# A 128 x 128 triangular inverse in a delta rule: 16-wide diagonal blocks on VectorE, three doubling levels on TensorE

**Profile.** The page is one execution under the profiler, slowest core; times in us unless marked ns, Lnnn a source line. Parts: engine busy times, 40 slices in busy tenths (PEclk is TensorE's granted clock), DMA queues, the critical chain, the costliest instruction groups (busy, mean ns, idle before and its releaser), DMA issues.

```text
span 635.4 us, 8376 instructions; the slowest of 8 cores (624.8 to 635.4 us)
## 1 busy us (share of the span) xinstructions
PE 596.0 (94%) x3302; PEld 472.9 (74%) x3302; DVE 370.1 (58%) x578; ACT 265.3 (42%) x491; POOL 26.3 (4%) x25
## 2 busy tenths in 40 slices
PE   2969998999999999989999999999798987999997
PEld 0638887789788888878898789888654444888885
DVE  4746888773535672566667454353450343688885
ACT  3336452533324332433343432134231253878873
POOL 3300007000000000000000000000000000000000
PEclk9979997999999999999999999999898999999999
DMA  7361130105101011031011010022968955599930
GB/s 233 92 196 46 34 100 0 34 2 166 34 2 33 1 35 34 1 99 34 1 35 34 0 34 1 2 67 65 308 256 308 319 204 226 188 336 337 335 128 33
DMA packets 9782, 69.78 MB, mean 110 GB/s; under 512 B 1136, under 2 KB 1392, under 8 KB 6800
## 3 DMA queue, kind: packets, MB, share of 16 engines
q1 hardware_dynamic: 9744, 69.26, 32.5%
HBM read 68.73 MB, written 0.52 MB: 109 GB/s over the span
## 4 chain that ended last, share of the span: by engine, by line
PE 84%; DMA 6%; DVE 5%; issue 2%; ACT 2%; POOL 1%; DVEq 0%; SPq 0%; ACTq 0%; POOLq 0%
PE ps L831 26%; PE ps L802 16%; PE ps L1122 7%; PE ps L1132 7%; PE ps L796 6%; PE ps L1037 4%; DMA x_raw<-xt 3%; PE ps L1056 2%; PE ps L1012 2%; PE ps L1024 2%; PE ps L996 2%; DMA wraw<-wstream 2%; PE ps L933 1%; DMA memT<-memx 1%; PE ps L978 1%
## 5 line engine op out<-in xcount | busy, mean ns | idle before, releaser
L831 PE MATMUL ps<-x_hi,w_hi 128*128 128x512 f32 x256 | 110.2, 431 | 1.9 <-DVE w_lo L1590 1.9
L831 PE MATMUL ps<-x_hi,w_lo 128*128 128x512 f32 x256 | 101.8, 398 | 0.0
L831 PE MATMUL ps<-x_lo,w_hi 128*128 128x512 f32 x256 | 101.5, 396 | 0.0
L1816 DVE TENSOR_TENSOR part_lo<-block,part_hi 128x1024 fp32r<-128x1024 f32 x64 | 74.7, 1220 | 18.2 <-ACT part_hi L1426 18.2
L1426 ACT CAST part_hi<-block 128x1024 fp32r<-128x1024 f32 x64 | 62.9, 1045 | 3.7 <-PE ps L1122 3.7
L831 PEld LDWEIGHTS ps<-x_hi,w_hi 128*128 128x128 f32 x256 | 49.4, 193 | 10.4 <-DVE w_lo L1590 2.2
L831 PEld LDWEIGHTS ps<-x_hi,w_lo 128*128 128x128 f32 x256 | 48.9, 191 | 11.1
L831 PEld LDWEIGHTS ps<-x_lo,w_hi 128*128 128x128 f32 x256 | 49.4, 193 | 7.7 <-issue 0.2
L1160 ACT COPY tmT<-ps 128x512 f32<-128x512 f32 x40 | 23.3, 584 | 72.1 <-PE ps L796 71.9
L802 PEld LDWEIGHTS ps<-tm,ltT 128*128 128x128 f32 x384 | 48.3, 194 | 3.0 <-ACT tmT L1160 1.3
L802 PEld LDWEIGHTS ps<-lt_t,tmT 128*128 128x128 f32 x384 | 48.1, 195 | 2.5 <-DVE lt_t L1631 0.6
(11 more groups left out here) (276 smaller groups left out, 1021.8 us busy)
## 6 DMA issues: line engine op xcount, KB each, us to landing
block<-wblocks SPq DMA_DIRECT2D x22, 2048.0 KB, 12.7
wraw<-wstream SPq DMA_DIRECT2D x28, 512.0 KB, 4.0
x_raw<-xt SPq DMA_DIRECT2D x8, 512.0 KB, 5.5
x_sq<-memtok SPq DMA_DIRECT2D x2, 512.0 KB, 5.0
memT<-memx SPq DMA_DIRECT2D x1, 1024.0 KB, 7.4
cst<-consts SPq DMA_DIRECT2D x1, 708.0 KB, 11.9
x_own<-x_mine SPq DMA_DIRECT2D x1, 512.0 KB, 21.9
out<-sq_t SPq DMA_DIRECT2D x2, 256.0 KB, 2.1
```

The lines of the kernel that those rows point to most:

```text
L831: op = mm(bank(bank_of(last)), w[:, k, :], r[:, k, halves[h]], start=(k == 0 and a == 0), stop=(k == KT - 1 and a == 2))
L1816: tt_(part_lo[SLOT[B_FF + n // QUARTERS]][:, n % QUARTERS, :], raw_part(n), part_hi[:, n % HI_SLOTS, :].bitcast(F32), ALU.subtract).then_i ...
```

**Starting point.**

| what | value |
|---|---|
| time, median of 3 runs | 636.95 us (636.35 to 637.56) |
| span of the profiled execution, slowest core | 635.4 us |
| spans of the 8 cores | 624.8 to 635.4 us |
| TensorE matmul busy | 596.0 us (94%) |
| TensorE weight load busy (beside the matmuls) | 472.9 us (74%) |
| VectorE busy | 370.1 us (58%) |
| ScalarE busy | 265.3 us (42%) |
| TensorE's share of the chain that ended last | 84% |

**Computes.**

```python
L = jnp.where(strict, jnp.einsum("bhncd,bhnsd->bhncs", k_beta, k) * decay, 0.0)
T = lax.linalg.triangular_solve(eye + L, eye, left_side=True, lower=True)
u = jnp.einsum("bhncs,bhnse->bhnce", T, v_beta)
w = jnp.einsum("bhncs,bhnsd->bhncd", T, k_beta * jnp.exp(gc)[..., None])
...
def step(state, xs):
    v_new = u_n - jnp.einsum("bhcd,bhde->bhce", w_n, state)
    o = (jnp.einsum("bhcd,bhde->bhce", q_n * jnp.exp(gc_n)[..., None], state)
         + jnp.einsum("bhcs,bhse->bhce", intra_n, v_new))
    state = (state * jnp.exp(g_last)[..., None, None]
             + jnp.einsum("bhcd,bhce->bhde", k_n * jnp.exp(g_last[..., None] - gc_n)[..., None], v_new))
    return state, o
```

**Modification.** Levels 0 to 3 leave the doubling. `kk` now copies the 32-wide diagonal squares, masked to two 16-wide blocks each, of its unit into one tile for the four units of a pair of heads; `inv` turns that tile with VectorE's 32 x 32 transpose, so that each of the 128 partitions holds two 16 x 16 blocks of its own, inverts those by rows (products, then a sum along the innermost axis) and turns them back in both orientations; `spread` writes them into the block-diagonal `tm` and `tmT` of each unit. Levels 4, 5 and 6 stay as they were. Both heads of a pair must have their matrices before `inv` starts. `inv` is 22 instructions, each waiting for the one before it but the last two. `prep` builds the mask on the chip, and some tiles are placed elsewhere.

```diff
-def unit_steps(g, h):
...
-           (("kk", g, h), .87, [("D", .69), ("D", .69)]),
-           (("t1", g, h), .44, [("D", .69), ("D", .69)])]
-    for l in range(1, LEVELS):
+def unit_inverse(g, h):
+    out = [(("spread", g, h), 0, [("D", 1.4)])]
+    for l in range(FIRST, LEVELS):
         out += [(("lt", g, h, l), .85, [("D", .42)]), (("tlt", g, h, l), .85, [("D", .42)])]
         if l < LEVELS - 1:
             out.append((("tt", g, h, l), .44, [("A", .59)]))
...
+INV_STEPS = [1.2, 1.2, 1.4, 1.5, 1.5, 1.2]
...
-        stream("unit", [s for g in range(GH) for s in unit_steps(g, h)], True)
+        stream("unit", [s for p in range(PAIRS) for steps in (unit_matrix, unit_inverse) for g in (2 * p, 2 * p + 1)
+                        for s in steps(g, h)], True)
+    for p in range(PAIRS):
+        stream("unit", [(("inv", p, i), 0, [("D", d)]) for i, d in enumerate(INV_STEPS)], True)
...
+                after(("inv", p, 0), ("kk", g, h))
+                after(("spread", g, h), ("inv", p, len(INV_STEPS) - 1))
...
             def kk(g, h):
-                tt_(tmT[:, h, :, :], ltT[:, h, :, :], rep(cst[:, C_M0:C_M0 + P], 4), ALU.mult).then_inc(sem["g_m0"], 1)
-
-            def t1(g, h):
-                dve.wait_ge(*full("t1", g, h))
-                tt_(tm[:, h, :, :], four(bank("U%d" % h)), rep(ident, 4), ALU.add).then_inc(out_of(("t1", g, h)), 1)
-                tt_(tmT[:, h, :, :], tmT[:, h, :, :], rep(ident, 4), ALU.add).then_inc(sem["g_t0"], 1)
+                for b in range(4):
+                    p = slice(32 * b, 32 * b + 32)
+                    tt_(packed[p, u:u + P].rearrange("p (c n) -> p c n", c=4), own[p, :, 32 * b:32 * b + 32],
+                        rep(cst[p, C_B16 + 32 * b:C_B16 + 32 * b + 32], 4), ALU.mult).then_inc(sem["g_pack"], 1)
+            def inv(p, i):
+                if i == 0:
+                    dve.wait_ge(sem["g_pack"], 16 * (p + 1))
+                    step(nc.vector.transpose(turned[:, :].rearrange("p (j q) -> p j q", q=32),
+                                             packed.rearrange("p (m j) -> p j m", j=BASE)))
+                    y = turned[:, :].rearrange("p (j s a) -> p j s a", s=2, a=BASE)
+                    step(stt(at(INV_N, 0, [[n, n], [1, n]]), y[:, :, 0, :], -1.0, y[:, :, 1, :], ALU.mult, ALU.subtract))
+                elif i in (1, 2):
+                    for r in (range(1, 5), range(5, EIGHT))[i - 1]:
+                        step(tt_(prod([[r * r, 2], [r, r], [1, r]]), at(INV_N, r * n, [[two, 2], [0, r], [1, r]]),
+                                 at(INV_T, 0, [[two, 2], [1, r], [n, r]]), ALU.mult))
+                        step(nc.vector.tensor_reduce(at(INV_T, r * n, [[two, 2], [1, r]]), prod([[r * r, 2], [r, r], [1, r]]),
+                                                     AX.X, ALU.add))
+                elif i in (3, 4):
...
+                    step(tt_(cube, at(*left, [[n, EIGHT], [0, EIGHT], [1, EIGHT]]), right, ALU.mult))
+                    step(nc.vector.tensor_reduce(dst, cube, AX.X, ALU.add))
+                else:
+                    back = lambda ap: ap.rearrange("p (m j) -> p j m", j=BASE)
+                    nc.vector.transpose(back(packed), at(INV_T, 0, [[1, n], [0, 2], [n, n]])).then_inc(sem["inv_step"], 1)
+                    nc.vector.transpose(back(turned[:, :]), at(INV_T, 0, [[n, n], [0, 2], [1, n]])).then_inc(sem["inv_step"], 1)
+            def spread(g, h):
...
+                for dst, src, done in ((tm, packed, "tm_spread"), (tmT, turned[:, :], "tmT_spread")):
+                    blocks_of = src[:, u:u + P].rearrange("p (c n) -> p c n", c=4).unsqueeze(2).to_broadcast([P, 4, 4, 32])
+                    tt_(dst[:, h, :, :].rearrange("p c (b n) -> p c b n", b=4), blocks_of, same, ALU.mult
+                        ).then_inc(sem[done], 1)
```

More of the change, by code:

```diff
@@ L43 @@
 FT = FH // 2
-C_ID, C_TRI, C_ONE, C_BLK, C_M0, C_NEGF, C_NEGS, C_NEGI = (P * n for n in range(8))
+BASE, EIGHT = 16, 8
+FIRST = 4
+PAIRS = GH // 2
+C_ID, C_TRI, C_ONE, C_BLK, C_B16, C_NEGF, C_NEGS, C_NEGI = (P * n for n in range(8))
 C_LV = 8 * P
@@ L88, in last_read, with unit_matrix @@
             B_CO: ("wco", 1)}[old]
-def unit_steps(g, h):
[L94 to L97, removed]
-           (("kk", g, h), .87, [("D", .69), ("D", .69)]),
-           (("t1", g, h), .44, [("D", .69), ("D", .69)])]
-    for l in range(1, LEVELS):
+def unit_matrix(g, h):
+    return [(("k_t", g, h), .43, [("A", 2.), ("A", .3)]), (("k_g", g, h), 0, [("D", .23), ("D", .69)]),
+            (("k_e", g, h), 0, [("A", .2)]), (("k_d", g, h), 0, [("D", .69)]),
+            (("v_t", g, h), .44, [("D", .69)]),
+            (("dec", g, h), 1.1, [("A", 1.48)]),
+            (("kk", g, h), .87, [("D", .69), ("D", .9)])]
+def unit_inverse(g, h):
+    out = [(("spread", g, h), 0, [("D", 1.4)])]
+    for l in range(FIRST, LEVELS):
         out += [(("lt", g, h, l), .85, [("D", .42)]), (("tlt", g, h, l), .85, [("D", .42)])]
@@ L106, in unit_steps @@
     return out + [(("B", g, h), .87, [("A", .59)])]
+INV_STEPS = [1.2, 1.2, 1.4, 1.5, 1.5, 1.2]
+INV_OPS = [2, 8, 6, 2, 2, 2]
+INV_COUNT = sum(INV_OPS)
+INV_BEFORE = [sum(INV_OPS[:i]) for i in range(len(INV_OPS))]
 def silu_steps(*key):
@@ L125, in bank_of @@
         return "U%d" % (step[1] % 2)
-    if kind in ("k_t", "v_t", "dec", "kk", "t1", "lt", "tlt", "tt", "B"):
+    if kind in ("k_t", "v_t", "dec", "kk", "lt", "tlt", "tt", "B"):
         return "U%d" % step[2]
@@ L266, in make_order @@
     after(("prep",), ("cload",))
+    for p in range(PAIRS):
+        for g in (2 * p, 2 * p + 1):
+            for h in range(2):
+                after(("inv", p, 0), ("kk", g, h))
+                after(("spread", g, h), ("inv", p, len(INV_STEPS) - 1))
+    after(("kk", 0, 0), ("prep",))
+    after(("kk", 0, 1), ("prep",))
+    for h in range(2):
+        after(("gqc",), ("spread", GH - 1, h))
     after(("sq", 0), ("prep",))
@@ L447 @@
 gs_done beta_done negs_step negs_done conv_done silu_t silu_min silu_sig silu_done kf7_done
-g_ss g_ln g_gu g_eu g_diag g_m0 g_t0 gq_conv q_ss q_ln q_aq q_eaq q_diag
-fq_copied fq_sq fq_ss fq_ln fq_r fq_scaled fq_done fk_sq fk_ln fk_r fk_done
+g_ss g_ln g_gu g_eu g_diag g_pack inv_step tm_spread tmT_spread gq_conv q_ss q_ln q_aq q_eaq q_diag
+b16 fq_copied fq_sq fq_ss fq_ln fq_r fq_scaled fq_done fk_sq fk_ln fk_r fk_done
 max_done rl_done
@@ L527, in build_layer @@
         tmT = msb("tmT", [P, 2, 4, P])
+        z_sc = msb("z_sc", [P, EIGHT, EIGHT])
         gs = msb("gs", [P, 3, GH, NT])
@@ L547, in build_layer @@
         vb = msb("vb", [P, 2, S])
-        ltT = msb("ltT", [P, 2, 4, P])
+        ltT0 = msb("ltT", [P, 3, 4, P])
         sq_sum = tmT[:, :, :, :].rearrange("p h c n -> p (h c n)")
+        ltT = [[ltT0[:, 0, :, :], ltT0[:, 1, :, :]], [ltT0[:, 2, :, :], intra[:, :, :]]]
+        packed, turned = qf[:, :, :].rearrange("p g n -> p (g n)"), q_tmp
         gate_w = tm[:, 0, 0, :].rearrange("p (k g) -> p k g", g=GATES)
@@ L902, in kk @@
                 times4(("kk", g, h), bank("U%d" % h), k, k, P)
-            def t1(g, h):
-                pe.wait_ge(sem["g_m0"], nth("t1", g, h))
-                turn4(("t1", g, h), bank("U%d" % h), lambda c: tmT[:, h, c, :])
             def lt(g, h, l):
-                times4(("lt", g, h, l), bank("U%d" % h), lambda c: ltT[:, h, c, :],
+                if l == FIRST:
+                    pe.wait_ge(sem["tm_spread"], nth("spread", g, h))
+                times4(("lt", g, h, l), bank("U%d" % h), lambda c: ltT[g % 2][h][:, c, :],
                        lambda c: tm[:, h, c, :].rearrange("p (n two s) -> p n two s", two=2, s=2 ** l)[:, :, 0, :], P // 2)
             def tlt(g, h, l):
-                if l == 1:
-                    pe.wait_ge(sem["g_t0"], nth("t1", g, h))
+                if l == FIRST:
+                    pe.wait_ge(sem["tmT_spread"], nth("spread", g, h))
                 times4(("tlt", g, h, l), bank("U%d" % h), lambda c: tmT[:, h, c, :], lambda c: lt_t[:, h, c, :], P // 2)
@@ L1136, in _ @@
             follow({"gate": gate, "proj": proj, "gq": gq, "fq": lambda t: by_token(("fq", t)), "z": lambda t: by_token(("z", t)),
-                    "sq": sq, "ltok": ltok, "cum": cum, "k_t": k_t, "v_t": v_t, "dec": dec, "kk": kk, "t1": t1, "lt": lt,
+                    "sq": sq, "ltok": ltok, "cum": cum, "k_t": k_t, "v_t": v_t, "dec": dec, "kk": kk, "lt": lt,
                     "tlt": tlt, "tt": tt, "B": B, "rd": rd, "wr": wr, "q_t": q_t, "q_dec": q_dec, "kq": kq, "vnew": vnew,
@@ L1250, in k_t @@
                 for c in range(4):
-                    op = go(ltT[:, h, c, :], bank("U%d" % h)[:, P * c:P * (c + 1)], ACT.Square,
+                    op = go(tmT[:, h, c, :], bank("U%d" % h)[:, P * c:P * (c + 1)], ACT.Square,
                             accum_out=ss[:, g, h, 0, c:c + 1])
@@ L1283, in q_t @@
                 for c in range(GH):
-                    op = go(ltT[:, 0, c, :], bank("U0")[:, P * c:P * (c + 1)], ACT.Square, accum_out=q_sc[:, 0, c:c + 1])
```

(74 more changed lines are left out.)

**Effect.** Change in run time: +1.2%.

The changed kernel is slower. Its time is 1.012 times that of the kernel before (95% interval 1.0087 to 1.0153): 645.6 us against 636.65. The profiled execution has a span of 643.5 us, against 635.4.

What follows compares the result with a forecast made beforehand. The prediction took TensorE to bound the stretch where the change acts. From 637 us it took off 54 for removed TensorE work and added 9 for later scans and held-up evacuations: 592 us, range 578 to 612.

Steps and rivals of the forecast that it cites:

- What bounds the kernel: TensorE, busy 39.1 of 40 us from 120 to 160 us; time taken out there should come off the end.
- The TensorE time taken out: On TensorE, three levels of two products and one transpose for 8 units, plus level 0's transpose: 54.4 us less.
- VectorE's sum: VectorE loses 48 updates, gains packing, inversions (8 us each) and spreads (1.2 us each): about as much work as before.
- The 9 us for the later scans: Scans of heads 2 and 3 come late behind the second inversion, and VectorE holds up evacuations: 9 us added.
- the 7.4 us for the memory tokens: After the last projection, TensorE was said to wait 7.4 us already; there the later scan can show.
- The output projection and the MLP behind it should only shift.: Output projection and MLP, behind the later scans: claimed to move in time only; no size given.
- The way to a slower kernel: Inversions take several times the estimate and the pair's barrier leaves two scans without projections: 645 us; chance of slower 0.04.

**Why the prediction was wrong.**

The forecast was 592 us, with 0.93 for faster; 645.6 us were measured, 1.2% slower. The main cause of the slower kernel is the order that the scheduler made: the inversion was cut up by other work, and the last `B` stood behind the memory products. With the inversion raised in the scheduler's ranks, and the same instructions, the changed kernel took 625.4 us, 20.2 less, and was 1.9% faster than the kernel before. Two steps of the prediction failed besides: that TensorE time taken out comes off the end whole (of 50.9 us 35.2 did), and the 9 us for what the change puts in (43.5, of which the order is 20.2). With levels 1 to 3 left out and nothing put in, the kernel took 602.1 us; the changed kernel took 43.5 us more. The runs split that into three:

| what the kernel holds | us | step |
|---|---|---|
| kernel before | 637.3 | |
| levels 1 to 3 left out, nothing put in | 602.1 | -35.2 |
| packing, transposes, spreading and the wait for both heads put in, level 0 taken out | 616.9 | +14.8 |
| the 18 row instructions of each inversion put in, inversion in one piece | 625.4 | +8.5 |
| the change as it was made, inversion in pieces, memory products ahead of the last `B` | 645.6 | +20.2 |

The largest of the three, 20.2 us, is order alone, with not one instruction more or less. A single dependency in the scheduler that put the memory's key and value products behind the last unit brought 12.6 us by itself. Each step was planned anew, so the steps hold what the scheduler made of each. How the 14.8 us divide between the pair's wait and the packing and spreading stays open. The idle time of TensorE speaks for the wait: with these put in, it grew by 17.1 us in the two stretches, 84 to 164 and 240 to 320 us, where a pair's matrices are being made.

Point by point:

- **What bounds the kernel** ("TensorE time that is taken out there should come off the end", read from 39.6 of 40 us busy). This step failed. With the three levels out and nothing put in, 35.2 of 50.9 us came off: TensorE's busy time fell by 45.8 us, and its idle time rose by 10.7. So TensorE was full because projections and levels were there to fill it, not because each of its microseconds was needed. In the changed kernel TensorE stands idle for 20.3 of the 80 us from 84 to 164 us, against 3.9 before. Most of that is waiting for VectorE: 5.9 us for the keys' activation, 4.7 for split weights and 4.6 for the values, against 0.7 us for split weights and none for the other two before.

```profile
PE ps L824 <- DVE kf L1637: 5.9, 1, 5.9
PE ps L859 <- DVE w_lo L1643: 4.7, 2, 3.2
PE ps L824 <- DVE vf L1637: 4.6, 1, 4.6
...
PE ps L831 <- DVE w_lo L1590: 0.7, 1, 0.7
```

(Engine, line and what it waited for: us in total, times, longest; the last row is the kernel before.)

- **The TensorE time taken out**, 54.4 us, was sized well: step times after are 0.84 and 0.44 us as before. But busy time fell by 35.5 only, as other instructions ran at a lower clock. The windows of four microseconds below show the lower clock: where TensorE had been busy 0.50 of 4 us, or not at all, the next 4 us were granted 0.50, which is the lower level, 1.2 GHz. The cross-attention's scores, eight instructions, took 1.73 us before and 3.66 after the change, where 4 us windows show 0.55 and 0.60. Summed over all 4 us windows, (1 - clock) times busy time, an estimate of what the lower clock cost, is 9.6 us before and 31.6 after, 22.0 us more; 54.4 less 22.0 is 32.4, close to the 35.5. The Trainium skill ("TensorE: Matmul & The Clock Gate", What's actually happening) says that "the default state is throttled, and activity releases the throttle"; the trace agrees, since 0.50 follows 0.00 and 0.50 us of busy time. The forecast had no term for it: here a hole in TensorE's work was paid twice, as idle time and as slower work behind it.

```profile
124.00:128.00 4.00, 0.50 (x3) 0.50 (x4) 3.93 (x7) 1.12 (x4) 0.00 (x0) 0.83 0.00 0
128.00:132.00 4.00, 4.00 (x11) 2.88 (x11) 3.21 (x6) 0.00 (x0) 0.00 (x0) 0.50 0.00 0
...
520.00:524.00 4.00, 0.00 (x0) 0.00 (x0) 1.97 (x3) 3.27 (x10) 0.00 (x0) 0.83 1.01 430
524.00:528.00 4.00, 2.71 (x11) 2.34 (x12) 4.00 (x5) 3.02 (x4) 0.00 (x0) 0.50 0.68 291
```

(Windows of the changed kernel, columns as above.)

- **VectorE's sum** ("about as much as before"). It grew by 10.8 us. An inversion was put at 8 us, with 0.1 us for each small instruction, and has 10.1 us of instructions, the smallest of 0.15 us; a spread was put at 1.2 and takes two instructions of 0.69. These were near. What was not seen is that the inversion would be cut up: 19.0 us from first to last for the second pair. In one piece it takes 11.7.
- **The 9 us for the later scans** is the term that was far off. The mechanism was named rightly (the second pair waits for head 3, both scans come late), but it was sized from the tail alone. Everything put in cost 43.5 us, order included. The first scan starts at 202 us instead of 131, that of head 2 at 383 instead of 323, and the last `B` at 450 instead of 433. The reading behind it was off as well: the 7.4 us for the memory tokens are a piece of the chain, a transfer that ran beside TensorE's work. TensorE stood 3.6 us there, while VectorE, which had waited for the tokens, scaled them before it updated the state:

```profile
449.41 0.80 PE L933 MATMUL ps<-state,kf 128*128 128x128 f32 x2 [3.55 <-DVE state L1652]
```

- **"The output projection and the MLP behind it should only shift."** The MLP did: about 98 us from its first product to the end in both. What lies between did not: from the last projection to the MLP took 98 us before and 130 after. The last projection came 24 us earlier, and the memory products with it; they went ahead of the last `B`, and were used up before the output projection and the cross-attention, so that from 480 to 540 us TensorE was busy 40.7 us instead of 53.6, at a clock of 0.74. With the memory products put behind the last unit, the way from the last projection to the MLP still took 118 us; with the inversion in one piece, where some of them were left for the tail, 94.
- **The way to a slower kernel** that was named, the pair's barrier leaving the scans without projections, is a part of what happened. Its other half, inversions of several times the estimate, did not come: 10.1 us against 8. That its 645 us is what was measured is luck, as 20.2 us came from the list's order, which it does not name. The chance of 0.04 for a slower kernel was too low.

**What to carry to other kernels.**

An engine that is busy 99% of a stretch because lower-ranked work fills it up is full, and yet a microsecond less on it need not be a microsecond less at the end: ask which chain decides once the filler is gone, and whether the change makes that chain longer. Where the program's order is planned ahead, look at the new plan before believing in a change: here the memory products put ahead of one product of 1 us cost 12.6 us, and all the row arithmetic 8.5. And a low rank is no place for a long serial piece that others wait for.

**What the runs showed of the hardware.**

On VectorE a product over 2 elements in each partition takes 0.15 us and one over 98 takes 0.33, so the fourteen instructions for rows 1 to 7 of the 8-wide blocks (2.9 us by their means) cost less than the four over 512 elements (3.6 us). A 32 x 32 block transpose of 128 x 512 float32 values, read or written with a stride, takes 1.04 to 1.12 us, against 0.69 for a product of that size in the spreading.
